# A decoder layer on eight cores: earlier weight requests, a second rope table and another order in the first slot

## The edit

GpSimd waits for x tiles 0 and 1, not for all four, before it asks for weights. The rope table of tile 1 gets a place of its own (`tab1`, in the space that the `gate` rows take later) and is loaded in the prologue; the table of tile 2 is asked for in slot 1. In slot 0 TensorE goes through half of `L1`, the transposes of x tile 4, the q and k of tile 1, the other half of `L1` and the transposes of the roped tile 0; the square of x tile 5 stands ahead of the copies of v and the gate, its scaling at the end of slot 0's convolutions. The samples' sum of squares, their power and their norm move from slots 1 and 2 into the prologue, and their x is loaded ahead of the x tiles. `ret_bank` gives the same banks as before.

```diff
+    at(gm, "tab1", [128, 2, 8, 64])
...
 def sp_program(e, G, B, S, F):
...
+    e.dma_start(out=B["xsT"][:], in_=G["xsT"]).then_inc(S["d_xs"], 16)
     for T in range(4):
         e.dma_start(out=xbuf(B, T)[:], in_=G["xp"][cols(T), :]).then_inc(xsem(S, T), 16)
     e.dma_start(out=B["tab"][:], in_=G["c_rope"][cols(0)]).then_inc(S["d_tab"], 16)
     e.wait_ge(S["scT"], 1)
     sp_load_x(e, G, B, S, 4)
+    e.dma_start(out=B["tab1"][:], in_=G["c_rope"][cols(1)]).then_inc(S["d_tab1"], 16)
     e.dma_start(out=B["maskT"][:], in_=G["c_maskT"]).then_inc(S["d_mask"], 16)
-    e.dma_start(out=B["xsT"][:], in_=G["xsT"]).then_inc(S["d_xs"], 16)
...
-    if tau + 1 < NT:
-        e.wait_ge(S["rot"], tau + 1)
+    if 1 <= tau < NT - 1:
+        e.wait_ge(S["rot"], tau + 1 if tau >= 2 else 1)
         e.dma_start(out=B["tab"][:], in_=G["c_rope"][cols(tau + 1)]).then_inc(S["d_tab"], 16)
...
 def pe_program(e, B, S, F):
...
+            if hb == 1:
+                e.wait_ge(S["cst"], 1)
+                e.wait_ge(S["s_sq"], 1)
+                pe_sum(e, B, S, F, "7", "ss1", B["s_sq"])
...
 def pe_slot(e, B, S, F, tau):
...
-    if T != 1:
-        pe_L1(e, B, S, F, T)
-    pe_x(e, B, S, F, tau + 4)
-    pe_qkT(e, B, S, F, T)
     if T == 0:
+        pe_L1_half(e, B, S, F, 0, 0)
+        pe_x(e, B, S, F, 4)
         pe_qk(e, B, S, F, 1)
+        pe_L1_half(e, B, S, F, 0, 1)
+        pe_qkT(e, B, S, F, 0)
         pe_L1(e, B, S, F, 1)
+    else:
+        if T != 1:
+            pe_L1(e, B, S, F, T)
+        pe_x(e, B, S, F, tau + 4)
+        pe_qkT(e, B, S, F, T)
...
 def pe_bg(e, B, S, F, tau):
-    if tau == 1:
-        e.wait_ge(S["cst"], 1)
-        e.wait_ge(S["s_sq"], 1)
-        pe_sum(e, B, S, F, "3", "ss1", B["s_sq"])
...
 def act_slot(e, B, S, F, tau, c):
...
     if T == 0:
         act_L1(e, B, S, F, 1)
+        act_square(e, B, S, F, 5, B["h"][:])
...
-    if tau + 5 < NT + 4:
+    if 1 <= tau < NT - 1:
         act_square(e, B, S, F, tau + 5, B["h"][:])
...
 def dve_program(e, B, S, F):
...
+        if hb == 1:
+            e.wait_ge(S["full7"], F.up("7", "ss1"))
+            e.tensor_scalar(B["s_ms"][:], B["ps7"][:, 0:NS], 1.0 / D, EPS, ALU.mult, ALU.add).then_inc(S["free7"], 1)
...
+    e.wait_ge(S["s_rs"], 1)
+    dve_s_norm(e, B, S, "xsT", 0, "g_mix", c).then_inc(S["s_h"], 1)
     for tau in range(NT):
         dve_slot(e, B, S, F, tau, c)
...
 def dve_slot(e, B, S, F, tau, c):
...
-    dve_scale(e, B, S, F, tau + 4)
     if T != 1:
+        dve_scale(e, B, S, F, tau + 4)
         dve_rope(e, B, S, F, T)
...
     if T == 0:
         dve_rope(e, B, S, F, 1)
         dve_conv(e, B, S, F, 1, c)
+        dve_scale(e, B, S, F, 5)
...
 def pool_program(e, G, B, S, F):
...
-    for T in range(4):
+    for T in range(2):
         e.wait_ge(xsem(S, T), 16)
     for hb in range(4):
         pool_load_ada(e, G, B, S, F, hb)
...
     for T in range(4):
         pool_rr(e, B, S, F, T, c)
+    e.wait_ge(S["free7"], F.up("7", "ss1"))
+    e.tensor_tensor(B["s_rs"][:], B["s_ms"][:], B["nhalf"][:], ALU.pow).then_inc(S["s_rs"], 1)
```

More of the change, by code:

```diff
@@ L98 @@
     + ["dve", "act", "pool"]
-    + ["d_ident", "d_vfm", "d_c", "d_xs", "d_mask", "d_rot", "d_sst", "d_tab", "d_xt", "d_xe0", "d_xe1", "d_xe2", "d_xe3",
+    + ["d_ident", "d_vfm", "d_c", "d_xs", "d_mask", "d_rot", "d_sst", "d_tab", "d_tab1", "d_xt", "d_xe0", "d_xe1", "d_xe2", "d_xe3",
        "d_w0", "d_w1", "d_w2", "d_w3", "d_wri", "d_wout"] + ["d_win%d" % j for j in range(6)]
@@ L348, in out_banks, with ret_bank @@
     return LAST_BANKS[n % 3], LAST_BANKS[(n + 1) % 3]
+def ret_bank(T):
+    return "0" if T == NT - 1 else "6"
 def sp_program(e, G, B, S, F):
@@ L598, in pe_L1, with pe_L1_half @@
 def pe_L1(e, B, S, F, i):
+    for half in range(2):
+        pe_L1_half(e, B, S, F, i, half)
+def pe_L1_half(e, B, S, F, i, half):
     s, c = divmod(i, 4)
     hT = B["hT%d" % (s % 2)]
+    j, bank = ((4, "2"), (5, "3"))[half]
     e.wait_ge(S["free5"], F.up("5", "x", 4 * s + 3))
[L602 to L607, removed]
+    e.wait_ge(S["d_win%d" % j], 16)
+    pe_fill(e, S, F, bank, "L1", i)
+    for kc in range(8):
+        m = e.matmul(B["ps" + bank][:, :], B["win%d" % j][:, kc, cols(c)], hT[:, kc, :], start=kc == 0, stop=kc == 7)
+    m.then_inc(S["full" + bank], 1)
 def pe_L2(e, B, S, F, i):
@@ L642, in pe_slot @@
     if tau >= 2:
-        pe_retT(e, B, S, F, tau - 2, "6")
+        pe_retT(e, B, S, F, tau - 2, ret_bank(tau - 2))
     pe_bg(e, B, S, F, tau)
@@ L698, in pe_O @@
     s, t = divmod(T, 4)
-    retb = "0" if T == NT - 1 else "6"
+    retb = ret_bank(T)
     e.wait_ge(S["free" + retb], F.up(retb, "retT", T))
@@ L958, in act_program @@
         act_square(e, B, S, F, T, B["he%d" % T][:])
+    e.wait_ge(S["d_xs"], 16)
+    e.activation(B["s_sq"][:], B["xsT"][:], AF.Square).then_inc(S["s_sq"], 1)
     for bank, half in (("2", 0), ("3", 1)):
@@ L965, in act_program @@
         act_x(e, B, S, F, T)
-    e.wait_ge(S["d_xs"], 16)
-    e.activation(B["s_sq"][:], B["xsT"][:], AF.Square).then_inc(S["s_sq"], 1)
     for tau in range(NT):
@@ L1071, in act_slot @@
     e.activation(B["sg%d" % (T % 2)][:], B["ps1"][:, :], AF.Tanh, scale=0.5).then_inc(S["tg"], 1)
-    if tau + 5 < NT + 4:
+    if 1 <= tau < NT - 1:
         act_square(e, B, S, F, tau + 5, B["h"][:])
     if tau >= 2:
-        act_catr(e, B, S, F, tau - 2, "6")
+        act_catr(e, B, S, F, tau - 2, ret_bank(tau - 2))
     act_bg(e, B, S, F, tau, c)
@@ L1080, in act_bg @@
     if tau in (2, 3):
+        e.wait_ge(S["rot"], 2)
         act_row(e, B, S, F, "3", "gm", tau - 2, B["gate_m"])
@@ L1280, in dve_rope @@
     e.wait_ge(S["full01"], F.up("01", "qk", T))
-    e.wait_ge(S["d_tab"], 16 * (T + 1))
+    if T == 1:
+        e.wait_ge(S["d_tab1"], 16)
+    else:
+        e.wait_ge(S["d_tab"], 16 * max(T, 1))
+    tab = B["tab1"] if T == 1 else B["tab"]
     if T >= 1:
@@ L1286, in dve_rope @@
     m2 = B["m2"][:, :].rearrange("p (h t d) -> p h t d", h=8, t=2)
-    cos, sin = B["tab"][:, 0], B["tab"][:, 1]
+    cos, sin = tab[:, 0], tab[:, 1]
     e.tensor_tensor(m1, v, cos.unsqueeze(2).broadcast_to([128, 8, 2, 64]), ALU.mult)
@@ L1379, in dve_ret @@
     if t >= 2:
-        e.wait_ge(S["full6"], F.up("6", "retT", t - 2))
+        e.wait_ge(S["full" + ret_bank(t - 2)], F.up(ret_bank(t - 2), "retT", t - 2))
     e.tensor_tensor(B["ret%d" % (t % 2)][:], B["gn"][:], B["sg%d" % (t % 2)][:], ALU.mult).then_inc(S["ret"], 1)
@@ L1429, in dve_bg @@
         e.scalar_tensor_tensor(B["gsf"][:], B["modT"][:, 4, :, 16], 1.0, V(B, "g_ffn"), ALU.add, ALU.mult).then_inc(S["gsf"], 1)
[L1430 to L1435, removed]
     if tau == 8:
@@ L1854, in pool_bg @@
 def pool_bg(e, G, B, S, F, tau, c):
-    if tau == 1:
-        e.wait_ge(S["free3"], F.up("3", "ss1"))
-        e.tensor_tensor(B["s_rs"][:], B["s_ms"][:], B["nhalf"][:], ALU.pow).then_inc(S["s_rs"], 1)
     if 10 <= tau <= 13:
```

## What the kernel has to compute

```python
mod = (silu(c) @ w_ada + b_ada).reshape(B, 6, D)      # shift, scale, gate, for the mixer and the FFN
h = rmsnorm(x, g_mix) * (1 + scale_m) + shift_m
q, k, v, g_ret, x_lru, g_lru = split(h @ w_in)         # six blocks of 512 columns
qh, kh = rotary(heads(q)), rotary(heads(k))            # the rope tables
o = retention(qh, kh, heads(v))                        # chunks of 128 tokens
ret_out = silu(g_ret) * groupnorm(o)
lru_out = rg_lru(causal_dwconv(x_lru)) * gelu(g_lru)
x = x + gate_m * (concat(ret_out, lru_out) @ w_out)
h = rmsnorm(x, g_ffn) * (1 + scale_f) + shift_f
x = x + gate_f * ((gelu(causal_dwconv(h @ w_up_conv)) * (h @ w_up_gate)) @ w_down)
y = rmsnorm(x, g_final)
```

## Where the time went without the edit

| what | value |
|---|---|
| time, median of 3 runs | 962.71 us (961.15 to 964.74) |
| profiled execution, its own time | 964.82 us |
| span of its slowest core (core 3) | 962.9 us, granted clock 0.944 |
| spans of all cores | 951.1 to 962.9 us |
| TensorE busy (matmul) | 854.6 us, 89% |
| VectorE busy | 566.9 us, 59% |
| ScalarE busy | 428.2 us, 44% |
| GpSimd busy | 284.4 us, 30% |
| chain that ended last | TensorE 72%, VectorE 11%, DMA 7%, issue 6% |
| DMA engines' busy share, 0 to 14.6 / 14.6 to 26.3 / 26.3 to 45.5 us | 0.78 / 0.94 / 1.02 |
| TensorE busy, 61.5 to 75 / 75 to 93 / 93 to 117 us | 11.12 / 12.84 / 18.23 us |
| granted clock in those three | 0.88 / 0.81 / 0.86 |

### Profiler output for the unedited kernel

How to read it: one execution, slowest core, us unless ns; L and a number is a source line. 1 busy time by engine, 2 the same in 40 slices (tenths; PEclk the granted TensorE clock), 3 DMA queues, 4 the chain that set the end, 5 groups by cost and what they waited for, 6 DMA issues and landing times.

```text
span 962.9 us, 16208 instructions; the slowest of 8 cores (951.1 to 962.9 us)
## 1 busy us (share of the span) xinstructions
PE 854.6 (89%) x5244; PEld 426.5 (44%) x5244; DVE 566.9 (59%) x1001; ACT 428.2 (44%) x719; POOL 284.4 (30%) x400
## 2 busy tenths in 40 slices
PE   0457788999888889999999889999999999999996
PEld 0433454454444444444445554444444444444442
DVE  0063698878888687675464422576426763366643
ACT  3023779778586475572233312344324433243310
POOL 3121656545457454361114022011231103300000
PEclk9997899999899998888889889999999999999999
DMA  8999864474535365699999943310152002330002
GB/s 190 173 179 184 151 163 89 94 164 138 118 107 132 73 171 153 171 172 145 198 243 179 169 101 66 88 44 1 28 132 83 25 1 67 87 103 29 1 28 83
DMA packets 51906, 108.94 MB, mean 113 GB/s; under 512 B 10336, under 2 KB 20208, under 8 KB 50544
## 3 DMA queue, kind: packets, MB, share of 16 engines
q0 software_dynamic: 19920, 53.22, 34.6%
q1 hardware_dynamic: 31904, 54.68, 17.6%
HBM read 124.60 MB, written 21.82 MB: 152 GB/s over the span
## 4 chain that ended last, share of the span: by engine, by line
PE 72%; DVE 11%; DMA 7%; issue 6%; POOL 2%; ACT 1%; DVEq 0%; SPq 0%; POOLq 0%; ACTq 0%
PE ps L842 16%; PE ps L846 16%; PE ps L874 14%; PE ps L594 9%; PE ps L707 6%; DMA sb_wada<-w_ada 3%; PE ps L606 2%; PE ps L788 2%; DMA sb_tab<-c_rope 1%; DVE sb_m L1288 1%; DVE sb_rot L1292 1%; DMA sb_xe<-xp 1%; PE ps L586 1%; PE ps L929 1%; PE ps L572 1%
## 5 line engine op out<-in xcount | busy, mean ns | idle before, releaser
L842 PE MATMUL ps<-sb_hT,sb_wc 128*128 128x512 bf16 x704 | 172.3, 389 | 1.2 <-DVE sb_ac L1561 1.2
L846 PE MATMUL ps<-sb_hT,sb_wg 128*128 128x512 bf16 x704 | 172.1, 389 | 0.0
L1561 DVE SCALAR_TENSOR_TENSOR sb_ac<-ps,sb_vfm,sb_ac 128x511 f32<-128x511 f32 (+1 forms) x176 | 131.8, 749 | 56.0 <-ACT sb_ac L1137 39.4
L594 PE MATMUL ps<-sb_win,sb_hT 128*128 128x512 bf16 x512 | 129.6, 411 | 9.5 <-DVE sb_m L1290 5.2
L846 PEld LDWEIGHTS ps<-sb_hT,sb_wg 128*128 128x128 bf16 x704 | 69.8, 100 | 88.0 <-issue 20.2
L842 PEld LDWEIGHTS ps<-sb_hT,sb_wc 128*128 128x128 bf16 x704 | 69.9, 100 | 87.1 <-issue 19.8
L1136 ACT ACTIVATE sb_ucar<-ps 128x2 f32<-128x2 f32 x88 | 15.2, 172 | 200.0 <-PE ps L842 199.8
L874 PE MATMUL ps<-sb_wdn_hi,sb_aT 128*128 128x512 bf16 x448 | 103.0, 382 | 0.0
L1597 DVE TENSOR_TENSOR sb_yt<-ps,sb_gate_f 128x512 f32<-128x512 f32 x32 | 21.8, 690 | 109.8 <-PE ps L874 61.9
L1760 POOL TENSOR_TENSOR sb_h<-sb_xt,sb_sh_row 128x1024 bf16<-128x1024 f32 x28 | 68.7, 2454 | 58.6 <-DVE sb_xt L1258 43.3
L594 PEld LDWEIGHTS ps<-sb_win,sb_hT 128*128 128x128 bf16 x512 | 51.6, 104 | 77.7 <-issue 38.6
(11 more groups left out here) (252 smaller groups left out, 1302.5 us busy)
## 6 DMA issues: line engine op xcount, KB each, us to landing
sb_wada<-w_ada POOLq DMA_DIRECT2D x12, 1024.0 KB, 11.6
sb_tab<-c_rope SPq DMA_DIRECT2D x16, 512.0 KB, 7.3
sb_xt<-x_scr SPq DMA_DIRECT2D x16, 512.0 KB, 3.9
yp<-sb_yt SPq DMA_DIRECT2D x15, 512.0 KB, 4.8
sb_xt<-xp SPq DMA_DIRECT2D x12, 512.0 KB, 5.4
sb_win<-w_in POOLq DMA_DIRECT2D x6, 1024.0 KB, 48.2
sb_x1t<-xp POOLq DMA_DIRECT2D x12, 512.0 KB, 6.4
x_scr<-sb_x1t SPq DMA_DIRECT2D x12, 512.0 KB, 6.5
```

Source lines behind the costliest of these rows:

```text
L594: i = e.matmul(ps, hT[:, kc, cols(T % 4)], B["win%d" % j][:, kc, :], start=kc == 0, stop=kc == 7)
L842: i = e.matmul(B["ps" + bu][:, :], wc[:, c, kc, :], B["hT0"][:, kc, :], start=kc == 0, stop=kc == 7)
L846: i = e.matmul(B["ps" + bg][:, :], wg[:, c, kc, :], B["hT0"][:, kc, :], start=kc == 0, stop=kc == 7)
L1561: i = e.scalar_tensor_tensor(ac[:, sh:512], B["ps" + bu][:, 0:512 - sh], B["vfm"][:, o:o + 1], ac[:, sh:512], ALU.mult, ALU.add)
```

## Measured

Faster: a run takes 0.9% less time than it did.

The change makes the kernel faster by a little under one per cent: 954.91 us (median; the kernel before, timed beside it, 963.58 us), ratio 0.991 with a 95% interval of 0.9888 to 0.9933. The slowest of eight cores sets this time, and the granted clock differs from core to core and from run to run: in the profiled execution of before, cores 2 and 3 had 0.941 and 0.944 and the other six 0.962 to 0.965; after the change all eight had 0.958 to 0.968. The spans of all eight cores, averaged, go from 955.6 to 949.2 us, that is by 6.4 us. The six cores that had the same clock in both profiled executions go from 953.4 to 948.8 us, 4.6 us, the other two, whose clock rose, by 11.9 us: so part of the 8.7 us between the medians is clock.

A forecast was written before the change was run, and what follows sets the result against it. TensorE was taken to wait for transfers in the first 110 us, with matmuls the bound behind that. The terms 14.7 + 0.7 - 3.5 + 1 gave about 13 us won, so 950.0 us, range 945.5 to 956.5.

The forecast's parts named there:

- The prologue: Before the first slots: waiting for two x tiles starts the weights some 2.5 us sooner; 0.5 to 1 us won.
- The waits removed: First slots: waits for rope table, gate weights and x tile 5, plus the samples' sum, together 14.7 us of TensorE time.
- The new wait for weights: TensorE, ready at about 81 us, waits 3 to 4 us for the last projection weight, landing near 84 to 85.
- The clock: TensorE after the new wait for weights: a warmer clock returns 1 to 2 us of that wait.
- adding up TensorE's waits as if all of their time reached the end: First 110 us: TensorE waits for transfers, matmuls bind behind; microseconds won here should reach the end nearly whole.
- The way to the other side: Table and weights crowd, modulation weights land 2 to 3 us later, x tile 6 and third table take the rest: about 964 us.

## Review

### Why the prediction was right in kind and too large in size

Forecast were 950 us and a gain of about 13 us, by this sum: 14.7 us of TensorE's waits and work removed from the first two slots, 0.7 us won in the prologue, 3.5 us given to a new wait for weights, 1 us back from a warmer clock. The change took 954.91 us, before 963.58, ratio 0.991 (0.9888 to 0.9933), inside the forecast range of 945.5 to 956.5 but with two thirds of the gain; averaged over the cores of the two profiled executions it is half of it, 6.4 us. That the time fell inside the range owes something to luck: between cores of one granted clock (0.935 to 0.948) on another chip the change gained 7.0 us, and 963.58 less 7.0 would be 956.6.

**The main cause of the outcome.** In the first 90 us the kernel runs at the pace of one stream of weights: four 1 MB blocks of modulation weights and behind them the six blocks of the input projection. The change takes away two waits that stood beside this stream: the 13.78 us load of the second rope table, and the 5.19 us before the transposes of x tile 5. With the table alone the lead at the rope of tile 3 (the step that rotates its q and k) was 2.5 us, with all the rest but the table 3.8 us, with the whole change 6.4 us. The change does not take away the stream: the last projection block landed at 85.5 us on average, before at 84.5. That this is the bound was shown by taking 1 MB out of the queue (one modulation block left out): the block landed at 79.0 us, the ratio to the kernel before went to 0.9852, and the time between cores of equal clock fell by 12.5 us, where the change, on another chip, fell by 7.0.

**The prologue: wrong.** It was forecast that asking for weights some 2.5 us sooner wins 0.5 to 1 us. They were asked for 2.7 us sooner, and the fourth modulation block landed 1.0 us later (43.9 to 44.9 us), because the 512 KB of the second table now go through the same engines ahead of it: without the table the early request brought that block at 42.9 us, 1.0 us sooner, and with the table and no early request it came at 45.1 us. At the rope of tile 0 the change is 1.3 us behind (68.2 to 69.5 us), where the sum had 0.7 us won. With the wait for four x tiles put back, and all else of the change kept, the last block landed at 85.3 us, and cores of equal clock came 6.4 us below the kernel before, where the change, on another chip, came 7.0 below. This fits the Trainium skill's page "DMA: Bandwidth & Descriptors", section "Issuing engines are not separate DMA queues": transfers run on the same 16 engines and interleave, whichever engine asked for them. The traces agree: the table, asked for by SyncE, moved a block of GpSimd's queue by 1.2 us (43.9 to 45.1), and the DMA share is 1.03 between 14 and 20 us with the early request and 1.04 without it.

**The waits removed: right.** The wait for the weights of the LRU's gate fell from 2.38 to 0.33 us, the one for the rope and the one before x tile 5 vanished (the sum had taken its 5.19 us whole, where its text said most), and the samples' sum left slot 1. The q and k projections of tile 2 began 10 us sooner on the profiled cores (110.58 to 100.53 us).

**The new wait for weights: right in kind, a little short.** Forecast were 3 to 4 us and a landing at 84 to 85 us; the wait was 4.65 us on the profiled core and the landing 85.5.

**The clock: wrong.** A warmer clock was to return 1 to 2 us. Before, the 16 matmuls of vg (v and the gate of tile 0) took 5.93 us behind an idle stretch. After, the first eight took 1.89 us, but the other eight, behind their 4.65 us of waiting, took 3.57 us: the granted clock was 0.50 there, the lower of its two levels (1.2 of 2.4 GHz). That returns 0.5 us; and the q and k of tile 2, behind a stretch in which TensorE was busy 1.89 of 5.0 us, took 5.30 us for 16 matmuls that before took 3.62 us. Windows of the change on core 2 (busy times of TensorE, its weight loads, VectorE, ScalarE, GpSimd; then granted clock, DMA share, GB/s):

```profile
85.50:89.20 3.70, 3.60 (x11) 1.44 (x12) 0.00 (x0) 0.00 (x0) 0.00 (x0) 0.50 1.03 165
...
95.40:100.40 5.00, 1.89 (x39) 1.29 (x37) 3.37 (x6) 4.97 (x10) 0.91 (x5) 1.00 1.10 179
100.40:106.30 5.90, 5.83 (x29) 2.66 (x29) 3.27 (x5) 5.72 (x9) 2.75 (x4) 0.71 1.07 165
```

With these terms as measured the sum would be 14.7 - 1.3 - 4.65 + 0.5, about 9.3 us, an estimate from two cores and a mean. At the mask of tile 1's scores, the end of what the sum covers, the measured lead is 9.1 us on average (108.5 to 99.4 us).

**The step that failed most: adding up TensorE's waits as if all of their time reached the end.** Of the 9.1 us, 8.0 are left at the end of the rope of tile 2 (118.9 to 110.9 us), 6.9 at the square of x tile 7 (126.0 to 119.1), 6.4 at the rope of tile 3 and at that of tile 8. So 2.7 us went that the sum put at nothing. The next tile does not hang on TensorE alone: from the gate's tanh on, ScalarE worked 13 us with hardly a gap before it came to the square of x tile 6, and VectorE's program has the scaling of x tile 6, which needs the square, ahead of the rope. With that square moved ahead of two copies, it came 2.5 us sooner and the ropes of tiles 3 and 4 by 1.2 to 1.3 us. So ScalarE's order holds about 1 us of what is missing, in part through x tile 7, which is asked for only when x tile 6 is done. The transfer of x tile 7 took 9.1 us after the change, 6.9 before, and ScalarE waited 1.2 us for it on average, 0.1 before. The q and k of tiles 2 and 3 took 5.1 and 4.9 us on the six cores whose records are whole, 3.6 us before. The scaling of x tile 6 took 3.08 us instead of 1.28. The traces show these three, and no run isolates them.

**The way to the other side** named in the forecast, that table and weights crowd each other until nothing is left, did happen in part: the modulation block came 1 us later, not 2 to 3, and it was x tile 7, not x tile 6, that was waited for.

How much of the 8.7 us between the two medians is clock stays open in its last part: the means over eight cores say 6.4 us, the six cores of the same clock in both executions 4.6 us, the cores of equal clock on the other chip, of many executions, 7.0 us (962.3 to 955.3).

### What to carry to other kernels

When a stretch is fed by one saturated stream of transfers, asking earlier or moving another load ahead mostly changes whose bytes land first: here an early request brought a block 1.0 us sooner, and a 512 KB table put ahead of it took that back. Count the bytes that stand ahead of the last needed block; 1 MB less (as it lands in bfloat16; 2 MB of float32 are read) brought that block 6 us sooner and the end 5.5 to 6.1 us sooner. Removed waits may be added up only as far as the next place where the other engines meet: write down what each of them must have done before the following tile can start, and follow the longest of these chains, not the engine that was waiting. And measure a lead at the same kind of place in both kernels, at ends as well as starts: a step that one kernel stretches, as the last step of the rope of tile 2 before (3.83 us, after 1.23), hides 2.6 us from a reading of starts.

### What the runs showed of the hardware

The same VectorE scaling, 128 by 1,024 in float32 with two inputs in SBUF, took 1.28 us in most places and 3.08 us where it met GpSimd's DMA request (104.35 us, 0.84 us) and the GpSimd multiply behind it (105.21 to 106.49 us): it ended 1.09 us behind that multiply. In the kernel with the earlier square the scaling ran from 104.25 us, with GpSimd's multiply over since 103.6, and took 1.28 us. In the kernel before, the last step of the rope of tile 2, two inputs in SBUF again, took 3.83 instead of 1.23 us beside a GpSimd addition that ended at 119.70 us, and it too ended 1.09 us behind it. The Trainium skill's page "SBUF — State Buffer", section "SBUF: two separate sides", says that a VectorE operation with two SBUF inputs and a GpSimd operation that reads SBUF share a pair of ports as an exclusive lock: whichever starts first has it for the whole instruction, and the other waits. The traces agree that VectorE waits for the whole of GpSimd's operation; but they show it waiting for operations whose records start after its own (105.21 against 104.50 us, 117.35 against 116.96), and no run was made for it alone.

The granted clock moves the span of a core as much as the change does: on chip A of the experiments, runs of the kernel before had cores at 0.955 and more with a mean span of 953.7 us and cores at 0.935 to 0.948 with 961.7 us. Two kernels under one per cent apart have to be compared on cores of equal clock, or by places early in the trace.
